# VectorE and ScalarE take turns at the one-hots of the second spreading

**Trace summary.** How to read it: one execution, slowest core, us unless ns; L and a number is a source line. 1 busy time by engine, 2 the same in 40 slices (tenths; PEclk the granted TensorE clock), 3 DMA queues, 4 the chain that set the end, 5 groups by cost and what they waited for, 6 DMA issues and landing times. The chain is left out here.

```text
span 4244.5 us, 33253 instructions
## 1 busy us (share of the span) xinstructions
PE 3379.0 (80%) x12703; PEld 2272.9 (54%) x12703; DVE 2645.2 (62%) x3869; ACT 659.4 (16%) x1645; POOL 1480.1 (35%) x868
## 2 busy tenths in 40 slices
PE   7979999959857888889998693213899986799990
PEld 6858888847634333367776562113544445544430
DVE  2350000666986666465556689998767777766668
ACT  2430000102222222100000101223200027400010
POOL 0000000014534565434445445885233222322236
PEclk9989999979978888899999896555799985699995
DMA  5424444457966999989989787996599987799999
GB/s 167 131 90 159 149 149 158 131 201 290 400 250 269 424 423 424 389 318 343 363 329 366 302 319 304 415 420 287 242 421 419 421 341 258 276 424 423 424 422 374
DMA packets 367904, 1317.40 MB, mean 310 GB/s; under 512 B 19541, under 2 KB 237302, under 8 KB 238594
## 3 DMA queue, kind: packets, MB, share of 16 engines
q0 software_dynamic: 124416, 939.58, 54.4%
q1 hardware_dynamic: 242542, 375.35, 25.0%
q10 hardware_dynamic: 788, 0.36, 0.0%
HBM read 1308.38 MB, written 6.83 MB: 310 GB/s over the span
## 5 line engine op out<-in xcount | busy, mean ns | idle before, releaser
L231 POOL DMA_INDIRECT area<-in_peer_u_dram,area x544 | 941.7, 1731 | 2017.5 <-DVE area L242 929.3
L242 DVE CUSTOM_DVE_ANT_0 area<-area 128x2048 f32<-128x2048 f32 x544 | 1230.4, 2289 | 275.8 <-DMA area<-in_peer_u_dram,area 274.0
L1719 PE MATMUL PS<-area 128*128 128x512 f32 x2048 | 879.3, 592 | 0.0
L248 DVE SCALAR_TENSOR_TENSOR area<-area 128x2048 f32<-128x2048 f32 x288 | 677.0, 2351 | 193.4 <-DMA area<-in_peer_v_dram,area 167.5
L231 POOL DMA_INDIRECT area<-in_peer_v_dram,area x288 | 481.6, 1672 | 692.2 <-DVE area L248 600.7
L1719 PEld LDWEIGHTS PS<-area 128*128 128x128 f32 x2048 | 389.1, 190 | 489.8 <-issue 489.8
L1705 PE MATMUL PS<-area 128*128 128x64 f32 x1024 | 247.5, 426 | 352.0 <-issue 231.9
L1133 PE MATMUL PS<-area 128*128 128x256 f32 (+1 forms) x2048 | 474.3, 394 | 20.0 <-DMA area<-in_w_in_dram 15.0
L1133 PEld LDWEIGHTS PS<-area 128*128 128x128 f32 x2048 | 390.1, 191 | 102.0 <-DMA area<-in_w_in_dram 15.5
L1705 PEld LDWEIGHTS PS<-area 128*128 128x128 f32 x1024 | 227.0, 328 | 373.5 <-issue 260.6
L1182 DVE TENSOR_TENSOR area<-area,PS 128x256 f32<-128x256 f32 (+1 forms) x32 | 14.0, 437 | 461.1 <-PE PS L1143 461.1
(11 more groups left out here) (296 smaller groups left out, 2600.7 us busy)
## 6 DMA issues: line engine op xcount, KB each, us to landing
area<-in_peer_v_dram SPq DMA_DIRECT2D x128, 1024.0 KB, 9.1
area<-in_w_in_dram SPq DMA_DIRECT2D x56, 2048.0 KB, 8.1
area<-in_w_out_dram SPq DMA_DIRECT2D x16, 2048.0 KB, 9.3
area<-in_peer_wq_dram SPq DMA_DIRECT2D x16, 2048.0 KB, 9.5
area<-in_w_att_up_dram SPq DMA_DIRECT2D x16, 1024.0 KB, 5.5
area<-in_w_lru_up_dram SPq DMA_DIRECT2D x16, 1024.0 KB, 8.1
area<-in_peer_u_dram,area POOLq DMA_INDIRECT x544, 10.9
area<-in_x_prompt_dram SPq DMA_DIRECT2D x8, 1024.0 KB, 7.2
```

The lines of the kernel that those rows point to most:

```text
L231: g_.indirect_dma_start(ring[SLOT[c]], None, io[("peer_u", "peer_v")[table]][0], bass.IndirectOffsetOnAxis(ap=slot_col(eid0, eid1, tb, j), ...
L242: v.tensor_tensor_reduce(row, row, Xn[(0, 1, 0, 0, 1)[tb]], 1.0, 0.0, ALU.mult, ALU.add, act).then_inc(s_used, 1)
L248: v.scalar_tensor_tensor(dst, row, act, dst, ALU.mult, ALU.add).then_inc(s_used, 1)
L1719: ins = pe.matmul(PS[:, 4 * b + q, :], spread[i // 32][:, i % 32, P * b:P * (b + 1)], vrows[n % 3][:, 512 * q:512 * (q + 1)], start=False, ...
```

**Old kernel.**

| what | value |
|---|---|
| median of 3 runs | 4247.51 us (4239.66 to 4249.35) |
| profiled execution, its own time | 4246.32 us |
| its span in the profile | 4244.5 us |
| mean granted TensorE clock | 0.866 |
| busy: TensorE, VectorE, ScalarE, GpSimd | 3379.0, 2645.2, 659.4, 1480.1 us |
| moved by DMA | 1317.40 MB, mean 310 GB/s |

**Computes.**

```python
cid = i1[..., :, None] * N_KEYS + i2[..., None, :]      # N_KEYS = 128
eid = take_along_axis(cid, sel)                         # 8 heads x 16 choices a token
gate = softmax(best)
act = gelu(einsum('tkd,td->tk', peer_u[eid], xt))
out = einsum('tk,tkd->td', gate * act, peer_v[eid])
```

**Patch.** It changes the rule by which a batch's one-hot of i2 goes to an engine. Batches 0 to 31 stay with ScalarE and batches 32 to 63 go on alternating; of batches 64 to 127, all ScalarE's before, the odd ones are now VectorE's.

```diff
             def by_scalar(k):
 
-                return not 32 <= k < 64 or k % 2 == 0
+                return k < 32 or k % 2 == 0
```

**Estimate beforehand.** The prediction took ScalarE and TensorE in turn to bound the second spreading, with VectorE setting the pace after the change: four batches 11.6 us instead of 12.4, 16 x 0.85 = 13.6 us saved, giving 4234 us, range 4228 to 4242.

**After the run.** The changed kernel takes 4224.54 us (median of 6 runs, 4220.9 to 4227.57); the kernel before took 4248.43 us beside it (6 runs).

What follows compares the result with a forecast made beforehand.

Steps and rivals of the forecast that it cites:

- the stage was bound by ScalarE and TensorE in turn: Second spreading: TensorE's products (1.97 us), ScalarE's drain and one-hot (0.72 us) run in turn, 3.11 us a batch, 199 us for 64.
- VectorE would become the limit: Second spreading after the change: VectorE sets the pace, 11.6 us in four batches, above the alternating chain's 9.6 us.
- the tail would move as a block: Behind the second spreading: transfers are full with the same bytes left, so the tail shifts whole, neither giving back nor adding time.
- the granted clock in the stage would stay low: Second spreading: TensorE's granted clock is low there and should stay so; no size in us given.
- the term for VectorE's work in four batches: Second spreading: 4 x 3.11 - 2.23 + 2 x 0.69 = 11.6 us in four batches instead of 12.4.
- a batch with a row of u fills its 3.11 us: Second spreading, kernel before: VectorE is busy for the whole 3.11 us of each batch that has a row of u.
- The wait of 2.23 us: Second spreading, kernel before: VectorE waits 2.23 us for TensorE only in every fourth batch, the one without a row of u.
- the comparison was counted by the length of its record: Second spreading: VectorE gains one operation in every second batch, counted at the 0.69 us it takes in the first spreading.
- 16 x 0.85 = 13.6: Second spreading: the end moves 13.6 us earlier, at 2.9 us a batch, all of it on the path.
- The rival that was named: Second spreading: VectorE keeps its wait, 32 operations of 0.69 us add 22 us, 4270 us; slower by over 0.2% had chance 0.04.

**Why the gain was larger than forecast.**

**The main cause.** The second spreading makes the second half of the coefficient matrix, in 64 batches of four tokens: TensorE multiplies a one-hot of i2 by a one-hot of i1 that carries the coefficients (`hot1`, always VectorE's), and ScalarE copies the product out. Before, TensorE and ScalarE took turns in it: 1.97 us of products, then ScalarE's copy and its one-hot of i2, 3.11 us a batch and 12.44 us for four. The change takes every second one-hot off that chain. What is left of the chain needs 4.82 us for two batches (so measured where VectorE made one one-hot in four), 9.64 us for four, but VectorE's own work, with two comparisons more (one makes the one-hot of a batch), needs 11.02 us, and so VectorE sets the pace. The stage fell from 201.49 to 177.65 us, by 23.84 us, and the kernel by 23.9 us. The runs show both halves of it. With VectorE's comparison left out altogether (nobody made the odd one-hots) the kernel took 4205.3 us, and with the comparison done twice 4243.8 us, against 4224.5 us with one: about 19 us each way (16.2 and 18.1 us of it seen in the stage), so VectorE's work is the limit. With only every fourth batch given to VectorE the kernel took 4228.2 us, as one turn less a round brings the chain from 12.44 to 11.04 us.

**What held.** That the stage was bound by ScalarE and TensorE in turn: the kernel before with one useless comparison of VectorE more in each of the 64 batches took the same time (ratio 1.0001, 0.9992 to 1.0010). That VectorE would become the limit: in a window of 160 us it was busy for 158.06. That the tail would move as a block: 568.1 us before, 569.2 us after. That the granted clock in the stage would stay low: 0.50 before and after.

**The step that failed.** It is the term for VectorE's work in four batches, 4 x 3.11 - 2.23 + 2 x 0.69 = 11.6 us (four periods of the kernel before, less the one wait seen in them, and two comparisons); it measured 11.02 us. Two of its sizes were too large. First, "a batch with a row of u fills its 3.11 us" was not so (three batches in four have such a row of `peer_u`, which VectorE uses behind `hot1`). VectorE's work in it is 3.00 us, and the rest was a wait for TensorE of 0.10 us, which stood in no bracket because a short record of the operation before (0.08 us) lay over it. The wait of 2.23 us, too, was counted only from the end of a record, 0.08 us after the next operation could have started. Free of waits, four batches without comparisons are 11.02 - 2 x 0.61 = 9.80 us and not 10.21. Second, the comparison was counted by the length of its record, 0.69 us, but the next operation starts 0.61 us behind its start. Together this is 0.57 us in four batches; over 16 rounds the saving is 16 x 1.42 = 22.7 us and not 16 x 0.85 = 13.6. The last 1.1 us of the stage's 23.84 lie in its first round: TensorE's pairs start at 3472.26, 3477.05 and 3481.90 us, so four batches took 9.64 us there and not 11.02, and VectorE waited for TensorE in them (3.26 and 0.33 us). It had a head start: the first two batches' `hot1`, and the first odd one-hot, are made while TensorE is still at the products ahead.

The Trainium skill, "VectorE: DVE Perf Modes", in its section on the TRN2 errata, gives 691 ns for one fp32 `tensor_tensor` add of 512 elements, and the 0.69 us of the comparison's record agrees. The Trainium skill, "Vector Engine (DVE) Microarchitecture Reference", section "Measured stream behaviour on trn2", has 1.0417 ns a column and about 75 ns an instruction for operations behind one another, measured on integer streams of 1024 columns and more; worked out for 512 columns, that is an estimate of 608 ns, and the trace's 0.61 us from start to start agrees.

**The rival that was named.** That VectorE would keep its wait for TensorE, with the new operations on top, at 4270 us, did not come: of 16 waits with 37.0 us in the stage before, two with 3.6 us are left, both in its first 7 us, and in 3480 to 3640 us VectorE shows none.

**What to carry to other kernels.**

When work moves to an engine that then becomes the limit, add its work up by start-to-start times from a stretch where it waits for nothing, and not by the period of a stage that another engine paces: equal periods hide short waits. Where two engines alternate in a loop, taking one turn out of the loop is worth more than the operation's length (1.40 us in two batches for a one-hot of 0.72 us, as its copy and wait then overlap the next products), until the receiving engine's work is reached. Here a quarter of the one-hots brought the loop close to that point (VectorE still waited 0.54 us a round); the second quarter brought little more.

**What was not expected of the hardware.**

Records of VectorE in a row overlap: the 0.69 us comparison delays its follower by 0.60 to 0.61 us, also where two such comparisons stand one behind the other, and the 0.08 us read of the accumulator behind a row shares its start with the next operation (both at 3551.81). So a sum of record lengths overstates a full engine, and a tenth of a microsecond between the starts of two records, where they otherwise start together, can be a real wait for another engine.
